# Two of the first four modulation pieces contracted on TensorE instead of summed on VectorE, in a two-layer hybrid attention and MoE block

## What was changed

Pieces 0 and 2 no longer pass through VectorE. TensorE contracts them directly: for each of the piece's four blocks of 128 output columns, eight matmuls accumulate over the eight slices of 128 rows, with the 128x128 weights stationary and one column of `silu(c)` moving. That is 32 matmuls (64 instructions) for a piece, where there were 4 (8 instructions). Pieces 1 and 3 go the old way. The buffer of piece 0, which piece 3 is loaded into, is now released by TensorE's last matmul of piece 0 and no longer by VectorE's last addition; the same holds for the buffer of piece 2. TensorE's order is piece 0, 1, 2, the transposes of both token tiles, piece 3; before, it was 0, 1, transposes, 2, 3.

```diff
+    DIRECT = (0, 2)
...
+    def summed(a):
+
+        return sum(b not in DIRECT for b in range(a + 1))
...
                 if kind == "ada":
-                    sp.wait_ge(acc_ready, ada_order.index((l, j)) + 1)
+                    if j in DIRECT:
+                        sp.wait_ge(mod_done, j + 1)
+                    else:
+                        sp.wait_ge(acc_ready, summed(j))
...
+            def modulation_direct(j):
+
+                for n in range(2):
+                    pe.wait_ge(*((ring_landed[start[(0, "ada", j)] + 1], landed_hi[(0, "ada", j)]) if n else
+                                 (ring_landed[start[(0, "ada", j)]], landed[(0, "ada", j)])))
+                w = ring_ap(0, ("ada", j)).rearrange("p (k c) -> p k c", k=KD)
+                for b in range(KD // 2):
+                    q = KD * (j // 2) + KD // 2 * (j % 2) + b
+                    ins = contract(pb[:, mod_bank(j), q:q + 1], lambda k: w[:, k, b * P:(b + 1) * P],
+                                   lambda k: silu_c[:, 1, k:k + 1], KD)
+                ins.then_inc(mod_done, 1)
...
                     pe.wait_ge(ones_ready, 1)
-                    for j in range(2):
-                        modulation(0, j)
+                    pe.wait_ge(silu_ready, 1)
+                    modulation_direct(0)
+                    modulation(0, 1)
+                    modulation_direct(2)
                     pe.wait_ge(x_landed, 16)
                 transpose_x(2 * l, 0)
                 if l == 0:
                     transpose_x(0, 1)
-                    for j in range(2, 4):
-                        modulation(0, j)
+                    modulation(0, 3)
...
                 if l == 0:
-                    for j in range(4):
-                        modulation(0, j)
+                    modulation(0, 1)
+                    mod_evacuate(0, 0)
+                    modulation(0, 3)
                     for j in (2, 3):
                         mod_evacuate(0, j)
```

More of the change, by code:

```diff
@@ L261, in build @@
         silu_exp = sem("silu_exp")
+        silu_ready = sem("silu_ready")
         ones_ready = sem("ones_ready")
@@ L558, in _ @@
                 else:
-                    pool.wait_ge(acc_ready, 4)
+                    pool.wait_ge(acc_ready, summed(3))
                 for m, piece in enumerate((2, 5)):
@@ L607, in modulation @@
                 a = ada_order.index((l, j))
-                pe.wait_ge(acc_ready, a + 1)
+                pe.wait_ge(acc_ready, summed(a))
                 if a >= 4:
@@ L1128, in load_lent @@
                 if n >= 3 and lent[n - 3][1] != "wout":
-                    act.wait_ge(acc_ready, ada_order.index(lent[n - 3]) + 1)
+                    act.wait_ge(acc_ready, summed(ada_order.index(lent[n - 3])))
                 if l and j in OWN_ADA[:3]:
@@ L1257, in _ @@
             link(v.reciprocal(silu_c[:, 2, :], silu_c[:, 1, :]))
-            link(v.tensor_tensor(silu_c[:, 1, :], silu_c[:, 0, :], silu_c[:, 2, :], ALU.mult))
+            v.tensor_tensor(silu_c[:, 1, :], silu_c[:, 0, :], silu_c[:, 2, :], ALU.mult).then_inc(silu_ready, 1)
+            dve.wait_ge(silu_ready, 1)
             evacuated = []
```

## What the kernel has to compute

```python
for l in range(DEPTH):
    mod = jnp.einsum('bd,dn->bn', jax.nn.silu(c), ada_w[l]) + ada_b[l]      # ada_w[l]: 1024 x 6144
    sh1, sc1, g1, sh2, sc2, g2 = jnp.split(mod[:, None, :], 6, axis=-1)
    u = x * (1 + sc1) + sh1
    y = token_mixing(u, w_in[l], ...)       # projections, three attentions, gates, w_out
    x = layer_norm(ALPHA * x + (1 + g1) * y, ln1_g[l], ln1_b[l])
    u = x * (1 + sc2) + sh2
    y = moe_ffn(u, ...)                     # router, 64 experts, shared expert
    x = layer_norm(ALPHA * x + (1 + g2) * y, ln2_g[l], ln2_b[l])
```

## Baseline

| | value |
|---|---|
| measured, median of 3 (lowest to highest) | 1733.27 us (1731.92 to 1734.26) |
| the profiled execution's own time | 1733.55 us |
| its span | 1731.7 us |
| mean granted TensorE clock | 0.985 |
| TensorE busy (PE) | 1646.9 us, 95% |
| TensorE weight loads (PEld) | 986.2 us, 57% |
| VectorE busy (DVE) | 757.8 us, 44% |
| ScalarE busy (ACT) | 397.6 us, 23% |
| GpSimd busy (POOL) | 106.6 us, 6% |
| HBM traffic | 549.62 MB, mean 317 GB/s |
| chain that ended last | PE 91%, DVE 4%, DMA 2%, ACT 2% |

### Profiler output for the unedited kernel

The page is one execution under the profiler, slowest core; times in us unless marked ns, Lnnn a source line. Parts: engine busy times, 40 slices in busy tenths (PEclk is TensorE's granted clock), DMA queues, the critical chain, the costliest instruction groups (busy, mean ns, idle before and its releaser), DMA issues.

```text
span 1731.7 us, 22231 instructions
## 1 busy us (share of the span) xinstructions
PE 1646.9 (95%) x8264; PEld 986.2 (57%) x8264; DVE 757.8 (44%) x1935; ACT 397.6 (23%) x959; POOL 106.6 (6%) x171
## 2 busy tenths in 40 slices
PE   3999999989999999999979999999999999999994
PEld 3866888654444444444466778884544444444442
DVE  5465666253333333333254535643433333333335
ACT  1455320021111111111125642101111111111110
POOL 0122110020000000000011211001000000000001
PEclk8999999999999999999989999999999999999997
DMA  9664677398999999999447426755899999999990
GB/s 363 246 217 148 242 248 266 125 366 353 421 422 421 422 422 423 422 422 422 187 164 268 170 98 227 257 185 223 340 420 421 422 422 421 422 422 422 422 386 25
DMA packets 127825, 549.62 MB, mean 317 GB/s; under 512 B 7568, under 2 KB 14352, under 8 KB 78608
## 3 DMA queue, kind: packets, MB, share of 16 engines
q1 hardware_dynamic: 102720, 499.14, 71.7%
q10 hardware_dynamic: 24464, 47.52, 7.6%
q0 software_dynamic: 576, 2.10, 0.3%
HBM read 547.69 MB, written 1.05 MB: 317 GB/s over the span
## 4 chain that ended last, share of the span: by engine, by line
PE 91%; DVE 4%; DMA 2%; ACT 2%; issue 1%; ACTq 0%; POOL 0%; SPq 0%; DVEq 0%; POOLq 0%
PE pb L602 38%; PE pb L950 25%; PE pb L986 13%; PE pb L973 7%; DMA ring<-in_ada_w 1%; PE pb L740 1%; PE pb L751 1%; PE pb L961 1%; PE pb L963 1%; PE pb L767 1%; ACT uT L1064 1%; PE pb L618 1%; DMA ring<-in_w_in 1%; DVE xs L1513 1%; PE pb L647 1%
## 5 line engine op out<-in xcount | busy, mean ns | idle before, releaser
L950 PE MATMUL pb<-experts,ring 128*64 128x512 f32 x2016 | 450.4, 592 | 1.8 <-DVE ring L1656 1.8
L602 PE MATMUL pb<-uT,ring 128*128 128x256 f32 x1408 | 323.3, 383 | 3.3 <-DMA ring<-in_w_in 3.3
L950 PEld LDWEIGHTS pb<-experts,ring 128*64 128x64 f32 x2016 | 147.6, 137 | 283.4 <-issue 283.4
L602 PEld LDWEIGHTS pb<-uT,ring 128*128 128x128 f32 x1408 | 266.9, 191 | 44.7 <-DMA ring<-in_w_in 3.7
L986 PE MATMUL pb<-experts,ring 128*64 128x512 f32 x1008 | 233.8, 598 | 0.9 <-ACT ring L1049 0.9
L1665 DVE TENSOR_TENSOR ring<-ring,pb 128x256 f32<-128x256 f32 x64 | 26.9, 421 | 373.1 <-ACT ring L1170 373.1
L1683 DVE SCALAR_TENSOR_TENSOR y_half<-pb,gate_of,y_half 128x512 fp32r<-128x512 f32 x128 | 96.0, 750 | 184.4 <-ACT y_half L1180 184.4
L602 PEld LDWEIGHTS pb<-choose,u_half 128*128 128x128 f32 x1024 | 125.9, 190 | 50.1 <-issue 50.1
L1180 ACT ACTIVATE y_half<-pb,gate_of 128x512 fp32r<-128x512 f32 x128 | 87.9, 687 | 277.7 <-PE pb L986 277.7
L986 PEld LDWEIGHTS pb<-experts,ring 128*64 128x64 f32 x1008 | 67.7, 136 | 128.8 <-issue 127.4
L602 PE MATMUL pb<-choose,u_half 128*128 128x256 f32 x1024 | 138.7, 288 | 0.1
(11 more groups left out here) (164 smaller groups left out, 1352.1 us busy)
## 6 DMA issues: line engine op xcount, KB each, us to landing
experts<-in_w_gate SPq DMA_DIRECT2D x62, 2048.0 KB, 11.3
experts<-in_w_up SPq DMA_DIRECT2D x62, 2048.0 KB, 15.8
experts<-in_w_down SPq DMA_DIRECT2D x62, 2048.0 KB, 13.5
ring<-in_w_in SPq DMA_DIRECT2D x26, 2048.0 KB, 10.2
experts<-in_ada_w ACTq DMA_DIRECT2D x20, 2048.0 KB, 10.0
ring<-in_ada_w SPq DMA_DIRECT2D x8, 1024.0 KB, 12.7
ring<-in_w_br_b SPq DMA_DIRECT2D x4, 1024.0 KB, 7.6
ring<-in_w_br_c SPq DMA_DIRECT2D x4, 1024.0 KB, 12.9
```

What stands on the lines that cost most here:

```text
L602: ins = mm(dst, lhs(k), rhs(k), start=(k == 0), stop=(k == n - 1))
L950: ins = mm(pb[64 * e:64 * e + 64, 2, :], xg[:, k % HALF_K, o:o + CAP], expert(l, slot, e, last)[:, 0:2, k * F:(k + 1) * F], start=(k == 0) ...
```

## Expected

The prediction took TensorE's low-clock direct pieces to bound the opening, delaying uT from 34.7 to 45.7 us. With all later work waiting for uT, 1733.3 + 11 = 1744 us, range 1730.5 to 1747.

## On the chip

Run time went up by 0.65%.

The changed kernel took 1745.73 us (median of 4 executions, 1742.99 to 1746.59), the kernel before 1733.76 us beside it (1731.92 to 1734.54). The ratio is 1.0065, 95% interval 1.0052 to 1.0078: slower by about 12 us. The profiled execution took 1742.99 us at a span of 1739.9 us.

The account below looks back on a forecast made before the run.

Parts of the forecast that it names:

- the wait that sets the opening before: Opening until 34.7 us: piece 3's load, issued at 13.16 us, lands at 26.07; VectorE adds it until 32.1.
- at which of two rates the 64 instructions would go: Direct pieces on TensorE: 1.86 us for 8 at 1.2 GHz or 0.95 at 2.4 GHz; the slow rate thought likelier.
- the array hardly streams: Direct pieces on TensorE: a long run of one-column matmuls rather doesn't raise the clock, unlike the transposes.
- Its sum: TensorE's opening chain from 10.0 us to uT: uT starts at 45.7 us instead of 34.7, 11 us later.
- The term that was mis-sized: Each direct piece on TensorE at the low clock level: 64 x 0.225 = 14.4 us.
- The rest of the chain: TensorE's other opening work: piece 1 adds 1.9 us, the transposes 3.3, piece 3 about 1.0.
- piece 3 lands in time: Opening: piece 3's load, released at 24.4 us, lands early enough for TensorE's chain.
- The way to the other side: Opening: clock rises after 4 to 6 us, time 1729.6 to 1732.4 us; faster by over 0.2% given 0.10.
- hardly later: Opening, if the clock rises: piece 0 ends near 20 us, early enough to leave piece 3's landing almost unmoved.
- The last sum: TensorE's last matmuls before uT, if the clock rises: 0.95 us instead of 1.87.
- The total: Whole kernel: 1744 us predicted, between 1730.5 and 1747; slower by over 0.2% given 0.57.

## Afterwards

### Why the prediction was right, and what stays open

The changed kernel is 12 us slower (1745.73 against 1733.76 us). The main cause is TensorE's clock: the direct contraction of a piece is 64 instructions that each load 128x128 weights for one moving column, and in that form TensorE ran at the rate of its low level, 1.2 GHz, through all 29 us in which it did this work: 11 instructions in 2 us, the rate that goes with a granted clock of 0.50 where the trace records it, against 20 at 1.00. A piece takes 13.8 us, and two of them, with the sum of piece 1 and the transposes between and behind, hold up the first write of `uT` from 34.7 to 44.3 us. With the same instructions made to stream 128 columns each, so that the clock rose during piece 0, the loss shrank from 12 to 2 us.

Point by point:

- The prediction named the wait that sets the opening before: the load of piece 3 into piece 0's buffer, then VectorE's sum of it. That was right. VectorE's saved 11.4 us of busy time (757.8 before, 746.4 after) bought nothing: VectorE had waited 1.0 us for piece 3 to land before the change, and its sum of piece 3 was done 5.7 us before TensorE came to it after the change.
- It asked at which of two rates the 64 instructions would go, 0.95 or 1.86 us for 8 as the trace before showed both, and held the slow one for the likelier. It was: 0.215 us each in all 128. The reason it gave, that the array hardly streams, fits what came of changing the number of moving columns alone: with 128 instead of one, the rate went from 11 to 20 instructions in 2 us in the midst of piece 0, piece 2 took 7.4 instead of 13.8 us, and the kernel was only 0.15% slower than before (1736.8 against 1734.6 us). The converse: with the clock raised by 30 ordinary matmuls beforehand, the first one-column matmuls went at 20 in 2 us, then the granted clock fell from 1.00 to 0.50 while TensorE was busy without a break. The Trainium skill, on its page "TensorE: Matmul & The Clock Gate" in the section "Why this matters for your kernels", advises to keep TensorE busy continuously to have the full clock. By that rule piece 2 would have taken 7.4 us here, as it did with 128 columns; this trace does not agree with it for one-column matmuls, as TensorE was busy from 9.9 us to 39 us and piece 2, the last of that, still took 13.8. The measurement decides.
- Its sum was 11 us, and the trace has 9.6. The term that was mis-sized is the piece: 14.4 us predicted, 13.8 measured, twice. The prediction took 0.225 us for an instruction, which is not what its own row gives (1.86 us for 8 is 0.2325, or 14.9 us for a piece); a long run of them took 0.215. The rest of the chain came as said (1.7, 3.5 and 1.0 us for piece 1, the transposes and piece 3, against 1.9, 3.3 and 1.0).
- It said that piece 3 lands in time although piece 0's buffer is released so late. It did: VectorE was through with it at 36.7 us, and TensorE came to it at 42.4. The late release isn't harmless by itself, though. With only piece 0 contracted directly, it put the load at 24.1 us instead of 13.2 and moved `uT` by 4.8 us (39.5 against 34.7); the second direct piece then hides that delay behind its own.
- The way to the other side, a gain of 1 to 3.7 us if the clock rose during piece 0, was too bright. With the clock raised by 128 columns the kernel still lost 2 us. Piece 0 ended at 20.2 us and piece 2 at 28.3, about as said, but the buffer was then released 7 us later than before and piece 3 landed 1.4 us later, where the prediction had "hardly later". The last sum, which was to shrink from 1.87 to 0.95 us, kept its 1.87: 3.5 us of idling lay ahead of it, and the first projection behind it began at the low rate too (3.68 us for its first 32 instructions, as before).
- The total fitted (1744 predicted, 1745.7 measured), but that it fitted so closely is in part luck, and not all of it is explained. Two traces of the changed kernel account for 9.6 and 9.4 us at `uT`, and for 8.2 and 7.8 us at the end of the span. The executions without a trace had spans 3 to 5 us longer at the same mean clock (0.988 to 0.989). That the added instructions as such cost time was tried in one form: 112 of them in TensorE's idle time, with the modulation unchanged, made 0.08% (interval -0.02 to 0.17). The kernel with 128 columns says the same: it has the same added instructions, with `uT` 1.4 us late it was 2.2 us slower than the kernel before over 10 executions, so their mere presence does not cost 2 to 4 us beyond the opening. What does is open.

Open as well is a second place of loss, which two variants have. With one direct piece (1744.1 us, where 1738 was expected) and with the clock raised beforehand (1745.7 us, though `uT` was 3.3 us earlier than in the changed kernel) there is a stop. In the first, TensorE stops for 3.8 us without a visible releaser ahead of the first expert pair, the clock falls, and 7.6 us are lost between 345 and 404 us. A late load of TensorE's own instructions, behind the 2 MB weight transfers, would look like that, and an instruction packet does land between 394 and 396 us in that run, inside the stop; but others stand at such a place in the kernel before (390 to 392 us) and in the changed kernel's second trace (398 to 400 us) without any stop. That is an argument, not shown. The two traces with a stop have mean clocks of 0.983 and 0.979, the untraced executions of the changed kernel 0.988 to 0.989; that speaks against this stop as the source of their 3 to 5 us, but nothing shows it.

### What to carry to other kernels

Before a matrix-vector product is moved to TensorE, price it as weight loads at the low clock: n instructions of a 128x128 float32 load with one moving column took n x 0.215 us here, and neither their number nor an unbroken run of them helped. VectorE took 6.0 us for the same 512-column piece, and TensorE's sum over the partitions behind it 0.95 to 1.87 us, together little more than half of the direct 13.8. And ask who frees the buffer: an engine that reads a weight buffer longer delays the load that follows into it (24.1 us instead of 13.2), even where its result isn't waited for.

### What the runs showed of the hardware

- A granted clock of 1.00 in the windows is not always a high clock. In the changed kernel all windows from 10 to 46 us say 1.00, while 64 instructions take 13.8 us. In these traces the column followed the rate only after its first fall: with 128 columns the rate rose from 11 to 20 at about 16 us and the column read 1.00 on both sides. The number of instructions in a window tells: for these 128x128 float32 loads 11 in 2 us at 1.2 GHz, 20 at 2.4 GHz.
- The clock fell under a busy engine: 20, 17 and 11 instructions in three neighbouring windows of 2 us, all with TensorE at 2.00 us busy on one-column matmuls, at granted clocks of 1.00, 0.83 and 0.50.
- Transposes raised it, but not in every trace. In the kernel before, 8 instructions took 0.95 us right behind 16 transposes and 1.86 us before them, and in the changed kernel 1.18 us behind them, after 29 us of one-column matmuls; with the clock raised at the start, the granted clock is seen to go from 0.50 to 1.00 during them. In the kernel before with 112 idle-time instructions added, the 8 instructions behind the transposes took 1.71 us.
